# Gates of a PEER layer in three bfloat16 parts instead of two float16 parts

### What is the reference?

```python
def peer(xn, w_query, sub_keys, expert_u, expert_v):
    ...
        e = (jnp.take_along_axis(i1, ci // PEER_TOPK, axis=-1) * N_KEYS
             + jnp.take_along_axis(i2, ci % PEER_TOPK, axis=-1))
        g = jax.nn.softmax(sc, axis=-1)
        u = expert_u[e]
        act = jax.nn.gelu(jnp.einsum('td,thkd->thk', xb, u).astype(jnp.float32))
        return jnp.einsum('thk,thkd->td', (g * act).astype(xb.dtype), expert_v[e])
```

### What does the change do?

The gates are split into three parts of bfloat16 without a scale, in place of two parts of float16 with a scale of 2^14. So each quad has twelve matmuls instead of eight, VectorE's gated one-hots are 128 x 384 instead of 128 x 256, and the split of the gates has five steps instead of three. The matmuls of a quad are also ordered otherwise: the parts of one token follow each other with the same stationary and the same PSUM columns, where before all four tokens of one part came first. The scale falls away from the eviction by ScalarE and from the multiplication by VectorE.

```diff
-F16 = mybir.dt.float16
+BF16 = mybir.dt.bfloat16
...
-GATE_PARTS = 2
-GATE_SCALE = 2.0 ** 14
+GATE_PARTS = 3
...
-        GP = sb("GP", [P, GATE_PARTS, T], F16)
+        GP = sb("GP", [P, GATE_PARTS, T], BF16)
...
-        halves = X[:, :, :].rearrange("p b d -> p (b d)").bitcast(F16)
+        halves = X[:, :, :].rearrange("p b d -> p (b d)").bitcast(BF16)
         FIRST_HOT = halves[:, 0:2 * 4 * P].rearrange("p (s n e) -> p s n e", s=2, n=4)
-        GATED_HOT = halves[:, 2 * 4 * P:2 * 4 * P * (1 + GATE_PARTS)].rearrange("p (s n a e) -> p s n a e", s=2, n=4, a=GATE_PARTS)
+        GATED_HOT = halves[:, 2 * 4 * P:4 * 4 * P * 2].rearrange("p (s n a e) -> p s n a e", s=2, n=4, a=GATE_PARTS)
...
-                for a in range(GATE_PARTS):
-                    for n in range(4):
+                for n in range(4):
+                    for a in range(GATE_PARTS):
                         last = pe.matmul(W4[:, q % 2, n * NK:(n + 1) * NK], FIRST_HOT[:, q % 2, n, :],
-                                         GATED_HOT[:, q % 2, n, a, :], start=a == 0 and n == 0,
-                                         stop=a == GATE_PARTS - 1 and n == 3, skip_group_check=True)
+                                         GATED_HOT[:, q % 2, n, a, :], start=a == 0, stop=a == GATE_PARTS - 1)
                 last.then_inc(gate_done, 1)
...
                act.activation(H[:, c:NK, 4 * quad:4 * quad + 4],
                                W4[:, quad % 2, :].rearrange("p (t e) -> p e t", t=4)[:, c:NK, :],
-                               ACT.Copy, scale=1.0 / GATE_SCALE).then_inc(gate_act, 1)
+                               ACT.Copy).then_inc(gate_act, 1)
...
             for a in range(GATE_PARTS):
-                scale = 1.0 if a else GATE_SCALE
-                step(dve.tensor_scalar(GP[:, a, :], A8[:, 2, :], scale, None, ALU.mult))
+                step(dve.tensor_copy(GP[:, a, :], A8[:, 2, :]))
                 if a + 1 < GATE_PARTS:
-                    step(dve.scalar_tensor_tensor(out=A8[:, 2, :], in0=A8[:, 2, :], scalar=scale, in1=GP[:, a, :],
-                                                  op0=ALU.mult, op1=ALU.subtract))
+                    step(dve.tensor_tensor(A8[:, 2, :], A8[:, 2, :], GP[:, a, :], ALU.subtract))
...
                 h = H[:, 0:c, 4 * quad:4 * quad + 4]
-                dve.scalar_tensor_tensor(out=h, in0=W4[:, quad % 2, :].rearrange("p (t e) -> p e t", t=4)[:, 0:c, :],
-                                         scalar=1.0 / GATE_SCALE, in1=h, op0=ALU.mult, op1=ALU.mult).then_inc(gate_dve, 1)
+                dve.tensor_tensor(h, W4[:, quad % 2, :].rearrange("p (t e) -> p e t", t=4)[:, 0:c, :], h, ALU.mult)\
+                    .then_inc(gate_dve, 1)
```

### What did one profiled run look like?

The page is one execution under the profiler, slowest core; times in us unless marked ns, Lnnn a source line. Parts: engine busy times, 40 slices in busy tenths (PEclk is TensorE's granted clock), DMA queues, the critical chain, the costliest instruction groups (busy, mean ns, idle before and its releaser), DMA issues.

```text
span 1238.4 us, 26842 instructions
## 1 busy us (share of the span) xinstructions
PE 1216.9 (98%) x9909; PEld 1162.2 (94%) x9909; DVE 715.1 (58%) x1499; ACT 707.2 (57%) x1276; POOL 649.2 (52%) x285
## 2 busy tenths in 40 slices
PE   7999999999999999999999999999999999999997
PEld 6888999999999999999999999999999888889886
DVE  3553069990177788875656656656548642357423
ACT  5585444444688787765455455454554555446554
POOL 7747868888877777760000000000067766677654
PEclk9999999999999999999999999999999999999999
DMA  6735545555554544456666655655574444454432
GB/s 244 261 108 191 192 145 189 198 189 192 195 172 156 171 157 169 156 192 198 195 194 190 195 192 192 198 188 196 179 258 167 137 136 137 137 184 143 136 136 102
DMA packets 59702, 218.73 MB, mean 177 GB/s; under 512 B 6720, under 2 KB 7016, under 8 KB 59248
## 3 DMA queue, kind: packets, MB, share of 16 engines
q1 hardware_dynamic: 57024, 206.14, 50.4%
q0 software_dynamic: 1760, 8.89, 1.9%
q10 hardware_dynamic: 848, 2.75, 0.6%
HBM read 215.50 MB, written 4.21 MB: 177 GB/s over the span
## 4 chain that ended last, share of the span: by engine, by line
PE 94%; ACT 2%; POOL 1%; DMA 1%; DVE 1%; issue 1%; DVEq 0%; SPq 0%; ACTq 0%
PE W L517 28%; PE A L517 28%; PE A L561 4%; PE A L541 4%; PE A L568 4%; PE A L546 4%; PE A L563 4%; PE A L542 4%; PE W L796 2%; PE A L694 1%; PE A L689 1%; PE A L691 1%; POOL ringl L450 1%; PE W L978 1%; DMA PICKT<-H 1%; PE W L949 1%
## 5 line engine op out<-in xcount | busy, mean ns | idle before, releaser
L450 POOL TENSOR_TENSOR ringl<-ring,ringh 128x1024 fp32r<-128x1024 f32 x137 | 337.9, 2484 | 148.2 <-ACT ringh L1048 130.0
L480 POOL TENSOR_TENSOR ringl<-ring,ringh 128x1024 fp32r<-128x1024 f32 x126 | 302.0, 2397 | 80.7 <-ACT ringh L1219 49.4
L517 PE MATMUL W<-XTh,ringh 128*128 128x256 f32 x1024 | 288.3, 282 | 0.1
L517 PE MATMUL A<-Hh,ringh 128*128 128x256 f32 x1024 | 282.8, 276 | 0.0
L517 PE MATMUL W<-XTl,ringh 128*128 128x256 f32 x1024 | 282.8, 276 | 0.0
L517 PE MATMUL W<-XTh,ringl 128*128 128x256 f32 x1024 | 282.7, 276 | 0.0
L517 PE MATMUL A<-Hl,ringh 128*128 128x256 f32 x1024 | 282.6, 276 | 0.0
L517 PE MATMUL A<-Hh,ringl 128*128 128x256 f32 x1024 | 282.6, 276 | 0.0
L1048 ACT ACTIVATE ringh<-ring 128x1024 fp32r<-128x1024 f32 x135 | 141.6, 1057 | 142.8 <-PE A L546 47.0
L1219 ACT ACTIVATE ringh<-ring 128x1024 fp32r<-128x1024 f32 x189 | 197.8, 1046 | 0.8 <-DMA ring<-exp_v 0.8
L517 PEld LDWEIGHTS W<-XTh,ringh 128*128 128x128 f32 x1024 | 192.3, 188 | 0.3 <-ACTq L1155 0.3
(11 more groups left out here) (272 smaller groups left out, 2030.5 us busy)
## 6 DMA issues: line engine op xcount, KB each, us to landing
ring<-exp_u SPq DMA_DIRECT2D x128, 512.0 KB, 3.2
ring<-exp_v SPq DMA_DIRECT2D x128, 512.0 KB, 4.2
ring<-w SPq DMA_DIRECT2D x72, 512.0 KB, 3.2
ring<-w_out SPq DMA_DIRECT2D x24, 512.0 KB, 3.2
ring<-w_in SPq DMA_DIRECT2D x20, 512.0 KB, 3.4
ring<-w_query SPq DMA_DIRECT2D x16, 512.0 KB, 4.1
skewed<-scratch POOLq DMA_DIRECT2D x1, 2048.0 KB, 10.8
H<-lng POOLq DMA_DIRECT2D x2, 1024.0 KB, 7.6
```

The source lines that it names most:

```text
L450: pool.tensor_tensor(ringl[:, slot, :], ring[:, slot, :], ringh[:, slot, :].bitcast(F32), ALU.subtract)\
L480: pool.tensor_tensor(ringl[:, slot, :], ring[:, slot, :], ringh[:, slot, :].bitcast(F32), ALU.subtract)\
L517: last = pe.matmul(dst, stationary[a], moving[b], start=start and n == 0, stop=stop and n == 2, skip_group_check=True)
```

### How fast was the old version?

| | before |
|---|---|
| median of 3 runs | 1239.41 us (1239.31 to 1240.29) |
| the profiled execution's own time | 1240.29 us |
| its span | 1238.4 us |
| TensorE matmul busy | 1216.9 us (98%) |
| VectorE busy | 715.1 us (58%) |
| ScalarE busy | 707.2 us (57%) |
| GpSimd busy | 649.2 us (52%) |
| TensorE's share of the chain that ended last | 94% |

### What did the forecast say?

TensorE was taken to bound the gate stage, so added time there moves the end one for one. 1239.4 us plus 13.9 us for the added matmuls gave 1253.3 us; stated 1253.6 us, range 1251.5 to 1257.5 us.

### What happened to the run time?

New time over old: 1.0127, so slower.

The changed kernel takes 1255.7 us in the median of four runs (1253.68 to 1257.48), the kernel before 1239.56 us. The ratio is 1.0127 with a 95% interval of 1.0111 to 1.0141: slower by 16.1 us. Three more runs of the changed kernel took 1254.29, 1254.86 and 1255.45 us; with them the median of seven is 1254.86 us, 15.3 us more than before. The forecast was 1253.6 us, with a range of 1251.5 to 1257.5 us.

A forecast was written before the change was run, and what follows sets the result against it.

The forecast's parts named there:

- 13.9 us for 256 matmuls: Gate stage, TensorE: four more gate matmuls a quad at 54 ns each, 0.218 us a quad over 64 quads.
- The order of the matmuls: Gate blocks on TensorE: three parts of one token back to back should cost little, up to 3 us allowed.
- VectorE off the path: Gated one-hot builds: 0.54 us more a quad, just fitting in 0.58 us of idle late in the stage.
- The error that the forecast held more likely: Late in the stage: VectorE's builds grow more than estimated and bind, at about 1257 us; slower in all had chance 0.96.
- The start of the stage: Before the first gates are applied: two more splitting steps and two longer builds, about 2 us, fit in 3.19 us idle.
- The sum: Whole kernel: 1239.4 us plus 13.9 us for the added gate matmuls gives 1253.3 us; 1253.6 us was stated.
- The strongest way to the other side: Gate blocks: three matmuls with one stationary run at a third of the cost each, time stays 1239.4 us; chance of same 0.03.

### Why was the prediction right, and the term that it left out?

**The main cause.** The change makes TensorE do four more matmuls of 128 columns for each of 64 groups of four tokens (a quad, whose gate matmuls form a block), on an engine that is never idle in that stage. Each block went from 0.43 to 0.65 us, 14.3 of the 17.3 us by which the stage grew; longer expert columns between the blocks are the other 3.0 us. The kernel before with only those four matmuls added, still in float16 and in the old order, has a stage of 216.6 us; the changed kernel has 216.7 us, the kernel before 199.4 us. With the third product left out of the changed kernel, the block was back at 0.43 us.

**An added matmul costs 56 ns, not 54.** The forecast divided blocks of eight and sixteen by their counts, got 54 ns, and added 13.9 us for 256 matmuls. The blocks grew by 14.3 us, 56 ns for each added one. Inside a block the gate matmuls start 55 to 56 ns apart (one step in each block is 66 ns), but the expert matmul behind the last one starts only 28 to 29 ns after it, in blocks of eight, ten and twelve alike; a mean over the block mixes this short step in. The Trainium skill ("TensorE: Matmul & The Clock Gate", "Back-to-back issue gap") gives N / 2.4 + 2.5 ns for an isolated one, 55.8 ns at 128 columns, and about 81 ns for a sustained stream with weight loads; in this trace, with a load for each matmul, it is 56 ns, so the first agrees and the second is not seen.

**The order of the matmuls.** The forecast allowed it up to 3 us. It is worth nothing: the changed kernel with the old order took 1255.8 us against 1255.7, with a stage of 216.7 us in both, and the kernel before with the new order 0.9999 of its time, with a stage of 199.4 us in both.

**VectorE off the path.** The forecast put 0.54 us a quad on the longer builds; they cost 0.53 us (608 against 475 ns each), and VectorE's idle time late in the stage fell from 0.36 us to nothing without a wait of TensorE for it. The error that the forecast held more likely, builds that hold TensorE up and bring about 1257 us, did not come: TensorE never waited for one. With the builds cut back to 256 elements the stage stayed at 216.6 us. They would cost if TensorE were quicker: with the third product left out and the long builds kept, TensorE waited 2.3 us at the end of the stage. The Trainium skill ("VectorE: DVE Perf Modes", "The TRN2 errata") has a fixed cost and one element a cycle at 0.96 GHz; 128 more elements are 133 ns by it, and the trace shows 133 ns.

**The start of the stage.** The forecast said that two more splitting steps and longer first builds would fit in 3.19 us of idle time. VectorE's wait before the first gates are applied fell to 1.45 us, so 1.7 us of the 3.19 us were used, and the first gate matmul moved from 348.1 to 348.3 us.

**Low by 2.1 us, for one missing term and one sized too small.** Against the median of all seven runs it was low by 1.3 us. The sum held only gate matmuls, 0.4 us too little for them, and took the expert columns between them as fixed. Every second column grew from 2.82 to 2.92 us, 30 x 0.10 = 3.0 us. With both the forecast would have been 17.3 us above the kernel before, which the stage shows; that the whole kernel lost 15.3 to 16.1 us goes with differences of about 2 us from run to run behind the stage. The range held the result because it left room for a cost of the order and for waits on VectorE, and neither came: that it also covered the longer columns was luck.

The longer columns lie in TensorE's own stream: a matmul of 256 columns starts every 113 ns or every 118 ns, at the same granted clock. The runs rule out the order, bfloat16 (four float16 matmuls added to the kernel before bring the longer columns too) and VectorE's longer builds. What they show is a pattern: after blocks of ten or twelve the pace alternates from column to column, and after blocks of eight it stays as it was. It stayed fast through the stage of the kernel before, and slow through the stage of the run that left the third product out, where the last three columns ahead of the gates already ran at 118 ns, though the 63 before them, parted from them by six other matmuls, had run at 113 ns. In each of the eight profiled runs the pace changed only where other matmuls stood between the columns, never inside an unbroken stream of them, though such a stream is up to 123 columns long. What in the chip makes the two paces, and why the longer blocks switch them, stays open. The formula N / 2.4 + 2.5 ns of the Trainium skill ("TensorE: Matmul & The Clock Gate", "Back-to-back issue gap") gives 109 ns for 256 columns; both measured paces lie above it.

**The strongest way to the other side did not come.** It held that three matmuls in a row with the same stationary might cost a third each. Each still took 56 ns with a weight load of its own, in either order.

### What carries over to other kernels?

On an engine that is never idle, added instructions cost what they cost in the trace; price them from the difference between two blocks of the same shape, not from one block's length over its count. Then ask whether the unchanged stream between the blocks keeps its pace: 4.5 ns on each of 24 matmuls in every second column was about a sixth of the 17.3 us, and no view of waits shows it; the timeline and the counts per stretch do. An engine with just enough slack costs nothing until the bounding engine gets quicker.

### What did the runs show of the hardware that was not expected?

The same unrolled stream of 256-column float32r matmuls runs at 885 or at 851 per 100 us, with 1.00 of the clock granted and no idle time in both. Nearly a whole stage can keep the slower pace, the first 123 of the 128 down columns, 13.1 us, in one run of the kernel before with four more matmuls, whose other runs were at 1254.7 and 1255.0 us as well as 1268.1 and 1271.0 us. This may be what spreads the runs of a kernel so widely (1243.65 to 1261.58 us in one case, and 5 of 26 runs of the kernel before at 1244.5 to 1246.2 us, where a stage at the slower pace would add about 6 us), but only profiled runs show the pace, so that is argued and not shown.
